# Sums of squared attention keys as float32r products of a high and a low part

## What was changed

ScalarE now squares the keys twice: once into `d_sqh`, of type float32r (the high part), and once into `d_sq` in float32 as before. VectorE subtracts the first from the second into `d_sql` (the low part, float32r, in the place of `d_sq`). `d_sqh` takes the place of `d_var`, which is written later in the head. TensorE adds the products of both parts with `half_ones` in PSUM: four float32r products of 512 columns a head where two float32 products of 512 columns were. In head 0 the sum stands one step of k later. On VectorE the subtraction follows the S5 table in heads 0 and 2, and comes ahead of the S5 states in heads 1 and 3.

```diff
+    d_sql = nc.alloc_sbuf_tensor_at("d_sql", [P, T], F32R, offset=BASE + df.at)
     df.at += 4 * T
     d_var = nc.alloc_sbuf_tensor_at("d_var", [P, T], F32, offset=BASE + df.at)
+    d_sqh = nc.alloc_sbuf_tensor_at("d_sqh", [P, T], F32R, offset=BASE + df.at)
...
-            pe.wait_ge(s("d_sqk_ready"), h + 1)
-            for hf in range(2):
-                ins = mm(pX[:, hf * HALF:(hf + 1) * HALF], half_ones[:], d_sq[:, hf * HALF:(hf + 1) * HALF], start=True, stop=True)
+            pe.wait_ge(s("d_sqk_ready"), 2 * h + 1)
+            for n, part in enumerate((d_sqh, d_sql)):
+                if n:
+                    pe.wait_ge(s("d_sql_ready"), h + 1)
+                for hf in range(2):
+                    half = slice(hf * HALF, (hf + 1) * HALF)
+                    ins = mm(pX[:, half], half_ones[:].bitcast(F32R), part[:, half], start=(n == 0), stop=(n == 1))
             ins.then_inc(s("d_ssk_full"), 1)
...
-            mid = {4: lambda: k_sums(h)}
+            mid = {4 if h else 5: lambda: k_sums(h)}
...
             freed(act, ("dk", h))
+            act_(d_sqh[:], d_k[:], ACT.Square).then_inc(s("d_sqk_ready"), 1)
             act_(d_sq[:], d_k[:], ACT.Square).then_inc(s("d_sqk_ready"), 1)
...
+        def key_squares(h):
+
+            dve.wait_ge(s("d_sqk_ready"), 2 * h + 2)
+            TT(d_sql[:], d_sq[:], d_sqh[:].bitcast(F32), SUB).then_inc(s("d_sql_ready"), 1)
...
             if h % 2:
+                key_squares(h)
                 states(h // 2 + 1)
             else:
                 in_tables(h // 2 + 1)
+                key_squares(h)
```

## What the kernel has to compute

```python
def rms_norm(x, g):
    y = xf * lax.rsqrt(jnp.mean(xf * xf, axis=-1, keepdims=True) + EPS)
    return (y * g.astype(jnp.float32)).astype(x.dtype)
...
def diff_attention(q, k, v, q_g, k_g, ...):
    q = rms_norm(q.reshape(Bn, S, DIFF_HEADS, 2, DIFF_DH), q_g) * DIFF_DH ** -0.5
    k = rms_norm(k.reshape(Bn, S, DIFF_HEADS, 2, DIFF_DH), k_g)
```

## Baseline

| | |
|---|---|
| lowest, median and highest time of three runs | 568.41, 591.74, 591.8 us |
| time of the profiled execution | 568.47 us |
| its span on the slowest core, and on all cores | 566.7 us; 562.6 to 566.7 us |
| TensorE products (PE), busy | 550.8 us, 97% |
| TensorE weight loads (PEld), busy | 474.7 us, 84% |
| VectorE (DVE), busy | 378.4 us, 67% |
| ScalarE (ACT), busy | 222.8 us, 39% |
| DMA | 111.92 MB, mean 198 GB/s |

### One profiled run, no edit

How to read it: one execution, slowest core, us unless ns; L and a number is a source line. 1 busy time by engine, 2 the same in 40 slices (tenths; PEclk the granted TensorE clock), 3 DMA queues, 4 the chain that set the end, 5 groups by cost and what they waited for, 6 DMA issues and landing times.

```text
span 566.7 us, 9464 instructions; the slowest of 8 cores (562.6 to 566.7 us)
## 1 busy us (share of the span) xinstructions
PE 550.8 (97%) x3696; PEld 474.7 (84%) x3696; DVE 378.4 (67%) x936; ACT 222.8 (39%) x366; POOL 67.0 (12%) x126
## 2 busy tenths in 40 slices
PE   8789999998999999999999999999999999999996
PEld 6468888887888887777877878999999999999884
DVE  5799958997695739787784986763033176555782
ACT  4665542611251125344245342323212354333761
POOL 2000000001031100310111101210100013222200
PEclk9899999999999999999999999999999999999998
DMA  8996253814357451544452126776799899999881
GB/s 232 332 344 202 75 150 112 242 57 118 112 126 220 124 188 64 167 126 145 153 159 58 38 113 204 264 233 205 236 293 327 261 311 324 322 326 329 282 290 37
DMA packets 33214, 111.92 MB, mean 198 GB/s; under 512 B 3857, under 2 KB 6737, under 8 KB 32786
## 3 DMA queue, kind: packets, MB, share of 16 engines
q1 hardware_dynamic: 24562, 87.27, 47.4%
q0 software_dynamic: 6848, 22.71, 13.6%
q10 hardware_dynamic: 1760, 1.33, 1.0%
HBM read 107.23 MB, written 2.90 MB: 194 GB/s over the span
## 4 chain that ended last, share of the span: by engine, by line
PE 91%; DVE 4%; ACT 2%; DMA 1%; issue 1%; POOL 0%; DVEq 0%; ACTq 0%; POOLq 0%
PE pB L705 23%; PE pA L753 12%; PE pB L753 10%; PE pA L705 8%; PE pX L1170 5%; PE pY L753 4%; PE pB L767 2%; PE pA L767 2%; PE pY L705 2%; PE pX L705 2%; PE pB L775 1%; PE pY L1025 1%; DMA ada_ring<-in_ada 1%; PE pX L1047 1%; PE pX L995 1%; PE pY L789 1%
## 5 line engine op out<-in xcount | busy, mean ns | idle before, releaser
L705 PE MATMUL pB<-h_hi,w_lo 128*128 128x512 f32 x208 | 63.8, 394 | 0.0
L705 PE MATMUL pB<-h_hi,w_hi 128*128 128x512 f32 x176 | 59.6, 420 | 0.0
L705 PE MATMUL pB<-h_lo,w_hi 128*128 128x512 f32 x176 | 55.5, 397 | 0.0
L1656 DVE CUSTOM_DVE_ANT_0 ada_ring<-ada_ring,c_bc 128x1024 f32<-128x1024 f32 x34 | 40.2, 1218 | 15.5 <-DMA ada_ring<-in_ada 15.1
L705 PEld LDWEIGHTS pB<-h_hi,w_lo 128*128 128x128 f32 x208 | 39.2, 189 | 8.8
L753 PE MATMUL pA<-h_q,w_raw 128*128 128x130 f32 x320 | 39.9, 277 | 0.1
L705 PEld LDWEIGHTS pB<-h_lo,w_hi 128*128 128x128 f32 x176 | 33.5, 190 | 7.5
L753 PEld LDWEIGHTS pA<-h_q,w_raw 128*128 128x128 f32 x320 | 37.5, 190 | 2.1 <-issue 1.6
L705 PEld LDWEIGHTS pB<-h_hi,w_hi 128*128 128x128 f32 x176 | 31.0, 190 | 9.1 <-issue 4.0
L641 POOL DMA_DIRECT2D ada_ring<-in_ada x16 | 11.5, 721 | 172.6 <-DVE mod_raw L1656 132.3
L753 PE MATMUL pB<-h_q,w_raw 128*128 128x130 f32 x224 | 27.9, 277 | 0.2 <-ACT g_vT L1288 0.2
(11 more groups left out here) (473 smaller groups left out, 1171.8 us busy)
## 6 DMA issues: line engine op xcount, KB each, us to landing
w_raw<-in_w_in SPq DMA_DIRECT2D x52, 512.0 KB, 5.4
w_raw<-in_w_up SPq DMA_DIRECT2D x44, 512.0 KB, 6.7
ada_ring<-in_ada POOLq DMA_DIRECT2D x16, 1024.0 KB, 6.3
down_raw<-in_w_down SPq DMA_DIRECT2D x22, 512.0 KB, 7.2
ada_place<-in_ada SPq DMA_DIRECT2D x6, 1024.0 KB, 23.4
w_raw<-in_w_branch SPq DMA_DIRECT2D x12, 512.0 KB, 5.8
w_raw<-in_w_out SPq DMA_DIRECT2D x8, 512.0 KB, 6.7
xT<-in_x SPq DMA_DIRECT2D x3, 1024.0 KB, 9.8
```

What stands on the lines that cost most here:

```text
L705: ins = mm(dst[:, hf * HALF:(hf + 1) * HALF], w[:, k, :], h[:, k, hf * HALF:(hf + 1) * HALF], start=start, stop=stop)
L1656: return v.tensor_tensor_reduce(out=tile, in0=tile, in1=c_bc[:], scale=1.0, scalar=0.0, op0=MUL, op1=ADD, accum_out=mod_raw[:, n:n + 1])
```

## On the chip

Run time went up by 0.89%.

| | before | after |
|---|---|---|
| time, undisturbed runs | 567.8, 568.4 us | 571.8 to 575.0 us, median 572.4 (7 runs) |
| ratio to before, with its 95% interval | | 1.0089 [1.006, 1.0118] |
| profiled execution | 568.47 us | 573.46 us |
| span of the slowest core, and of all | 566.7; 562.6 to 566.7 us | 571.7; 560.6 to 571.7 us |
| PE, DVE, ACT busy on the slowest core | 550.8, 378.4, 222.8 us | 552.8, 382.8, 226.5 us |

What follows compares the result with a forecast made beforehand. TensorE was taken as the bound; 0.81 us saved in each of three heads, less 0.2 us in head 2, gave 2.2 us, so 568.47 became 566.3 us, 8 times in 10 between 564.2 and 569.2 us.

Steps and rivals of the forecast that it cites:

- the sum costs TensorE 0.81 us less a head: Key sum in each attention head: old sum 1.73 us, new sum 0.92 us, so 0.81 us a head removed.
- head 2 gives nothing or loses 0.2 us: Head 2: VectorE subtracts only after an S5 table, TensorE waits about 1 us, the sum ends near 296.1 against 295.9.
- the four heads together gain 2.2 us: All four heads: three times 0.81 less 0.2 us is 2.2 us, taking 568.47 to 566.3 us.
- the 1.2 us on VectorE lie in slack in heads 0, 1 and 3: Heads 0, 1, 3: added subtraction of about 1.22 us delays key normalization, but scores needing it start several microseconds later.
- a shorter stream of products reaches the end almost whole: Attention heads and late weight-streaming stage: TensorE works without gaps, busy for all of 50.00 us late, so savings should last.
- a loss would come as waits in all four heads, ending at 570 us: All four heads: VectorE's 1.2 us delays key normalization, weight splits and modulation rows; TensorE waits more than saved; 570 us.
- The rival: All four heads: VectorE's added 1.2 us makes TensorE wait for more than it saved, 570 us; no separate chance given.
- The second rival: Late weight-streaming stage: the DMA engines' share of 0.97 could give the gain back, leaving 568.4 us; no separate chance given.

## Afterwards

### Why the prediction was wrong

**The cause.** A gain of 2.2 us was forecast; the kernel became about 5 us slower (572.4 us, ratio 1.0089), because in attention head 1 the added subtraction and the shorter sum together brought a DMA transfer onto the path. The buffer of adaLN modulation rows holds one pair, so its next transfer can be issued only when VectorE has used the last one. VectorE works in a fixed order, in which the next pair comes ahead of the maxima of the attention scores, and TensorE waits for these maxima before it makes the halo scores, small products that are written over the scores. The distance from the issue of the transfer to the start of the scores fell from 5.8 to 3.9 us. The transfer took 5.2 to 8.8 us, and every core on which it took over 6.03 us made TensorE wait. With the new sum in head 1 alone the kernel took 572.25 us (ratio 1.0074); with head 1 alone put back to the old sum it took 566.2 us (ratio 0.9981); with the new sum in all four heads and that one transfer left out, so that VectorE did the same work on rows already in the buffer and two modulation values came out wrong, it took 565.43 us (ratio 0.9959).

**That the sum costs TensorE 0.81 us less a head: right in heads 0, 1 and 3.** It was read as 1.73 us before and forecast as 0.92 us; it measured 0.93 us in head 0 and 0.92 us in head 3, and in head 1 the way from the start of the sum to the scores became 0.79 us shorter. A float32 product of 512 columns cost 0.865 us and a float32r one 0.23 us. The Trainium skill, FP8 and Floating Point Precision, TensorE Precision Notes, has true FP32 as four passes through the array; the trace, at a ratio of 3.8, agrees.

**That head 2 gives nothing or loses 0.2 us, because VectorE subtracts only after an S5 table: right in kind.** TensorE idled there 0.88 us for the low part, and the sum took 0.34 us more than before.

**That the four heads together gain 2.2 us and that it reaches the end: right on the cores that did not wait, and only there.** By what was measured it is three times 0.80 less 0.34, 2.1 us. The four cores without a wait at the halo scores were at 561.5 us against 564.3 us before, and without the transfer the changed kernel and the kernel before differ by 2.9 us (1.6 to 4.2 us).

**That the 1.2 us on VectorE lie in slack in heads 0, 1 and 3: this step failed, in head 1.** It was judged by one user of VectorE's work, the scores that need the normalized keys, which were said to start several microseconds later. In head 1 they started 2.42 us later before the change and 0.50 us after it, so even that was too much to say, though it cost nothing. The user that did cost was another. Behind the subtraction VectorE's order in that head has the S5 states and two adaLN rows, whose end releases their buffer, and the round trip of that buffer (release, issue, transfer, use) has to end before VectorE makes the maxima. The trace of before held this: VectorE waited there for the transfer on all eight cores, for 0.25 to 3.0 us, without a wait of TensorE that the profile shows, and one core took 7.96 us from issue to use where about 7.95 us were to be had. It was a wait without cost with almost nothing left on that core.

**That a shorter stream of products reaches the end almost whole, because TensorE is the limit there: this was the second half of the same step.** By finishing the sum 0.8 us earlier, TensorE asks for the maxima 0.8 us earlier, while the transfer isn't issued earlier at all. Of the 1.9 us lost, 1.1 us are VectorE's and 0.8 us are the gain itself, as read from the traces before and after; no run changed one of them alone.

**That a loss would come as waits in all four heads, ending at 570 us: the size was near, the mechanism was another.** The rival did name the modulation rows, but as work that is delayed a little everywhere. It was one transfer in one head, on the cores where it was slow. The second rival, that the late stage with its DMA share of 0.97 would take the gain back, didn't come: TensorE was busy there for all of 50.00 us before and after, and without the awaited transfer the gain reached the end. The forecast of a loss also left out what multiplied it: behind the 2.74 us wait of the slowest core the granted clock fell from 1.00 to 0.50 (1.2 instead of 2.4 GHz) for over 8 us, and the stretch up to the transposed weights took 16.83 us, against 10.54 us on a core that didn't wait. So 2.7 us of waiting went with 9.0 us of lost time on that core. The Trainium skill, TensorE: Matmul & The Clock Gate, What's actually happening, describes a gate that sets the array's clock by how busy it has been lately, with these two levels; the windows of this core agree.

**What is open.** Why the transfer takes 5.2 us on one core and 8.8 us on another wasn't tested. In both traces the four slowest transfers are those of the four cores that issued it latest in their span. Nor was it tested whether the change itself made them slower (mean 6.05 us before, 6.59 us after). The fall of the clock was read from the traces and not removed by an experiment, so its share of the cost is a comparison of two cores. That head 1 alone decides is shown by the runs; how its 1.9 us divide between the subtraction and the shorter sum is read from traces.

### What to carry to other kernels

Before work is added to an in-order engine, look past its first consumer: follow every buffer that the engine releases behind the new work, through the transfer that this starts, to the engine's own next use of it. A wait that costs nothing in the profile (here VectorE for a DMA, 2 to 3 us on the slowest cores) is a sign that a reserve is being used. The reserve that is left is the time from when the waiting engine's result is ready to when the bottleneck engine asks for it. Later work in front of the wait shortens it from one side, and a faster bottleneck from the other. Where the metric is the slowest of eight cores, compare the spread of a transfer's latency over all cores with that reserve, not the time on the core that was profiled.

### What was not expected of the hardware

The same 1 MB transfer at the same place of the program took 5.2 to 8.8 us from issue to use, on different cores of one run. And the granted clock fell behind single waits of TensorE of 1.96, 2.22 and 2.74 us, but not behind one of 0.65 us, and the cost didn't go by their length: the stretch after the first three was 3.17, 1.64 and 6.29 us longer than on a core that didn't wait. With the new sum in head 1 alone a wait of only 1.03 us was followed by a stretch 4.68 us longer, one of 2.00 us by one 1.61 us longer.
